# A two-phase first projection and four banks for early projections and the lift, in a decoder layer

**Trace summary.** One profiled execution on the slowest core, in us unless ns is written; L12 is line 12 of the kernel. 1 busy time (PEld: TensorE's weight loads), 2 busy tenths in 40 slices (PEclk: granted clock), 3 DMA queues, 4 the chain that ended last, 5 costly groups with the idle time before them and its releaser, 6 DMA issues.

```text
span 1154.9 us, 14610 instructions
## 1 busy us (share of the span) xinstructions
PE 1095.5 (95%) x5758; PEld 517.8 (45%) x5758; DVE 415.8 (36%) x938; ACT 174.5 (15%) x364; POOL 122.5 (11%) x108
## 2 busy tenths in 40 slices
PE   7899999999999999999999999999999999999998
PEld 6778888853333343333333333333333333333323
DVE  5773766733313233222222222222222222222223
ACT  5454664310000000000000000000000000000000
POOL 6465446300000000000000000000000000000000
PEclk9999999999999999999999999999999999999999
DMA  7954820989999999999999999999999999999996
GB/s 271 335 191 166 272 113 12 373 353 424 427 429 426 428 427 429 430 428 427 428 428 430 429 427 428 428 429 429 428 428 428 429 428 428 429 428 427 428 427 274
DMA packets 49516, 438.88 MB, mean 380 GB/s; under 512 B 6626, under 2 KB 12838, under 8 KB 24646
## 3 DMA queue, kind: packets, MB, share of 16 engines
q1 hardware_dynamic: 49430, 438.23, 91.6%
q10 hardware_dynamic: 48, 0.13, 0.1%
HBM read 437.30 MB, written 1.05 MB: 380 GB/s over the span
## 4 chain that ended last, share of the span: by engine, by line
PE 55%; DMA 37%; DVE 4%; SPq 2%; issue 1%; ACT 0%; POOL 0%; DVEq 0%; ACTq 0%
PE bank L1723 32%; DMA ring<-in_w_e_up_dram 21%; DMA ring<-in_w_e_gate_dram 15%; PE bank L1701 3%; PE bank L1742 2%; PE bank L1717 2%; PE bank L1520 1%; DMA ring<-in_w_in_dram 1%; DVE w_lo L385 1%; PE bank L1521 1%; PE bank L1522 1%; PE bank L1762 1%; DVE hT_lo L1132 1%; PE bank L1566 1%; SPq L422 1%; SPq L444 1%
## 5 line engine op out<-in xcount | busy, mean ns | idle before, releaser
L1723 PE MATMUL bank<-ring,heads 128*64 128x512 f32 x3008 | 677.0, 597 | 18.9 <-DMA ring<-in_w_e_gate_dram 16.7
L1723 PEld LDWEIGHTS bank<-ring,heads 128*64 128x64 f32 x3008 | 204.0, 136 | 425.1 <-issue 377.9
L1276 DVE TENSOR_SCALAR heads<-bank 128x512 f32<-128x512 f32 x32 | 22.1, 692 | 304.5 <-PE bank L1723 304.5
L1328 DVE TENSOR_TENSOR x<-x,bank 128x512 f32<-128x512 f32 x124 | 79.9, 684 | 133.6 <-PE bank L1742 133.6
L385 POOL TENSOR_TENSOR w_lo<-ring,w_hi 128x512 fp32r<-128x512 f32 (+2 forms) x56 | 100.3, 1813 | 62.8 <-ACT w_hi L658 62.7
L819 ACT ACTIVATE work<-bank 128x256 f32<-128x256 f32 x32 | 12.3, 385 | 497.8 <-PE bank L1755 497.8
L1742 PE MATMUL bank<-heads,work 64*128 64x512 f32 x248 | 72.2, 641 | 0.0
L1701 PE MATMUL bank<-work,xn 128*128 128x128 f32 x512 | 64.1, 280 | 0.0
L658 ACT ACTIVATE w_hi<-ring 128x512 fp32r<-128x512 f32 (+2 forms) x84 | 58.8, 729 | 22.7 <-PE bank L1405 10.8
L1701 PEld LDWEIGHTS bank<-work,xn 128*128 128x128 f32 x512 | 61.2, 196 | 0.8 <-issue 0.8
L1304 DVE COPY heads<-bank 128x512 f32<-128x512 f32 x31 | 21.4, 692 | 84.7 <-PE bank L1762 84.7
(11 more groups left out here) (300 smaller groups left out, 954.3 us busy)
## 6 DMA issues: line engine op xcount, KB each, us to landing
ring<-in_w_e_up_dram SPq DMA_DIRECT2D x63, 2048.0 KB, 33.2
ring<-in_w_e_down_dram SPq DMA_DIRECT2D x63, 2048.0 KB, 32.6
ring<-in_w_e_gate_dram SPq DMA_DIRECT2D x62, 2048.0 KB, 31.7
ring<-in_w_in_dram SPq DMA_DIRECT2D x8, 2048.0 KB, 8.4
spare<-in_w_e_gate_dram SPq DMA_DIRECT2D x2, 2048.0 KB, 15.8
ring<-in_w_out_dram SPq DMA_DIRECT2D x2, 2048.0 KB, 7.8
ring<-in_w_in_dram SPq DMA_DIRECT2D x2, 1024.0 KB, 8.1
ring<-in_w_ck_dram SPq DMA_DIRECT2D x1, 2048.0 KB, 14.5
```

Source lines behind the costliest of these rows:

```text
L1276: nc.vector.tensor_scalar(e_g, banks[1][:, :], LIMIT, None, ALU.min).then_inc(g_made, 1)
L1328: ins = nc.vector.tensor_tensor(x[:, t, 512 * h:512 * h + 512], x[:, t, 512 * h:512 * h + 512], bank67[:, j % 2, :], ALU.add)
L1723: last = mm(bank[C * half:C * half + C, :], lhs(kk), w[:, k, 512 * half:512 * half + 512], start=(kk == 0 and m == "down"), stop=(kk == KD ...
```

**Old kernel.**

| what | before |
|---|---|
| time, median of 3 | 1158.24 us (1156.83 to 1159.37) |
| the profiled execution's own time | 1156.95 us |
| its span | 1154.9 us |
| PE busy | 1095.5 us (95%) |
| DVE busy | 415.8 us (36%) |
| ACT busy | 174.5 us (15%) |
| POOL busy | 122.5 us (11%) |
| q1, the weight queue | 438.23 MB, 91.6% of 16 engines |

**Reference program.**

```python
def hybrid_layer(x, g_attn, w_in, ...):
    h = rms_norm(x, g_attn)
    proj = h @ w_in
    q_n, kv_n, gate_n, qkv_f, f_logit, merge_logit = jnp.split(proj, [S1, S2, S3, S4, S5], axis=-1)
    ...
    k_c = rms_norm(compress(kv_n[:, :, 0], pos_cmp_k, w_ck1, b_ck1, w_ck2, b_ck2), kn_cmp)
    ...
    merge = jax.nn.sigmoid(merge_logit + b_merge).reshape(B, T, 2, D_MODEL)
    y = merge[:, :, 0] * (o_nsa @ w_up_nsa) + merge[:, :, 1] * (o_fox @ w_up_fox)
    x = x + y @ w_out
    x = x + moe_ffn(rms_norm(x, g_mlp), w_router, ...)      # 32 experts, top 4
    return x
```

**Change tried.** The first two projections become `project_first`: the high-part products of both row tiles, then the low-part products of both. Projections 0 to 3 and lifts 0 to 3 have a bank each (`PROJ`, `LIFT`); later ones alternate between two. Lifts 2 and 3 of the first mixer go ahead of the loop. ScalarE makes the first tile's high part ahead of the first weight chunk's, and one UP piece earlier. VectorE takes over the low parts OUT+4 and OUT+6, makes the second tile's low part ahead of the kv chunks', and copies `hid_a` ahead of `scale_q(1)`. The diff:

```diff
--- before.py
+++ after.py
@@ -86,6 +86,8 @@
         OB = [bank67[:, 0, :], bank67[:, 1, :]]
         LAST_BANKS = [[OB, [banks[1], banks[2]]], [TB, [banks[3], banks[0]]]]
         LAST_DOWN = [banks[3], banks[0]]
+        PROJ = [banks[0], banks[1], banks[2], banks[3]] + [banks[0], banks[1]] * 4
+        LIFT = [banks[0], banks[1], banks[2], banks[3]] + [banks[0], banks[1]] * 2
         LAST_TURN = [TB[0], banks[2]]
 
 
@@ -332,7 +334,7 @@
         N_SPLIT = KD * len(SPLIT)
         MERGE, UP, OUT, N_PIECES = N_SPLIT, N_SPLIT + 16, N_SPLIT + 16 + KD, N_SPLIT + 16 + 2 * KD
 
-        LOW_BY_VECTOR = [j for j in range(N_SPLIT) if j % 2 or (j >= KD and j % KD == 6)] + [OUT + 3, OUT + 5, OUT + 7]
+        LOW_BY_VECTOR = [j for j in range(N_SPLIT) if j % 2 or (j >= KD and j % KD == 6)] + [OUT + j for j in range(3, KD)]
         LOW_BY_GPSIMD = [j for j in range(N_PIECES) if j not in LOW_BY_VECTOR]
 
         def low_of(j):
@@ -668,11 +670,10 @@
 
                 act.wait_ge(kv_lead_in, 16)
                 nc.scalar.activation(w_hi[:, k, :], view["kv"][:, k, :], ACT.Copy).then_inc(hi_made, 1)
+            keep_high_tile(0, 0)
             keep_high_lead(0)
-            keep_high_tile(0, 0)
-            keep_high_lead(1)
             keep_high_tile(0, 1)
-            for k in (2, 3):
+            for k in (1, 2, 3):
                 keep_high_lead(k)
             for k in (4, 5):
                 keep_high(k)
@@ -697,7 +698,7 @@
                 ins.then_inc(kept_a, 1)
 
             for i in range(12):
-                b, t, ps = i // 2, i % 2, PJ[i % 2]
+                b, t, ps = i // 2, i % 2, PROJ[i]
                 if t == 1 and b < 5:
                     for k in range(KD):
                         if k < KD - 1:
@@ -780,13 +781,14 @@
                                          accum_out=sums[:, m, 1:2]).then_inc(p_made, 1)
                 keep_merge(EARLY + i)
                 keep_high(MERGE + EARLY + i + 3)
+            keep_high(UP + 3)
             keep_high_o(1)
             act.dma_start(b_down, a["b_e_down"][0]).then_inc(bdown_in, 16)
 
             for c in range(KD):
                 if c:
                     act.wait_ge(up_done, c)
-                keep_high(UP + c + 3)
+                    keep_high(UP + c + 3)
                 act.wait_ge(y_made, c + 1)
                 nc.scalar.activation(yT_hi[:, c, :], yT[:, c, :], ACT.Copy).then_inc(yT_hi_made, 1)
             for kk in range(3, KD):
@@ -895,8 +897,8 @@
                     keep_low(dve, nc.vector, KD * b + k, lo_made_v)
             keep_low_tile(0)
             keep_hT_tile(R_GA, [PJ[0], PJ[1], S[0], S[1]], 0, 1)
+            keep_low_tile(1)
             keep_low_chunks(0)
-            keep_low_tile(1)
 
             dve.wait_ge(vec_turned, 1)
             step(nc.vector.tensor_copy(vcol[:, KD:R_ALL], TB[0][:, KD:R_ALL]))
@@ -914,7 +916,7 @@
             def head_scale(i, c0, n_heads, dst):
 
                 dve.wait_ge(inv_made, n_inv[0])
-                nc.vector.tensor_tensor(dst, PJ[i % 2][:, c0:c0 + n_heads * DH].rearrange("p (h d) -> p h d", d=DH),
+                nc.vector.tensor_tensor(dst, PROJ[i][:, c0:c0 + n_heads * DH].rearrange("p (h d) -> p h d", d=DH),
                                         col(rrq[:, 0:n_heads], DH), ALU.mult).then_inc(proj_read_v, 1)
 
             head_mean(0, G)
@@ -946,8 +948,8 @@
                         for g in range(G):
                             last = nc.vector.tensor_tensor(dst[:, g], tv[:, g], pcol[:, g], ALU.add)
                 last.then_inc(blk_made, 1)
+            head_scale(3, 0, G, kw_tok[:, 1])
             make_blocks(0)
-            head_scale(3, 0, G, kw_tok[:, 1])
             make_blocks(1)
 
             dve.wait_ge(gates_kept, 2)
@@ -966,18 +968,19 @@
 
                 dve.wait_ge(inv_made, n_inv[0])
                 for u in range(G):
-                    last = nc.vector.tensor_tensor(q_tok[:, t, :, u, :], PJ[t][:, 256 * u:256 * u + 256].rearrange("p (i d) -> p i d", d=DH),
+                    last = nc.vector.tensor_tensor(q_tok[:, t, :, u, :], PROJ[4 + t][:, 256 * u:256 * u + 256].rearrange("p (i d) -> p i d", d=DH),
                                                    col(rrq[:, 4 * u:4 * u + 4], DH), ALU.mult)
                 last.then_inc(proj_read_v, 1)
             head_mean(4, HN)
             keep_low_chunks(3, (1,))
             scale_q(0)
-            keep_low_chunks(3, (3, 5, 6, 7))
+            keep_low_chunks(3, (3, 5))
             head_mean(5, HN)
-            scale_q(1)
-
+            keep_low_chunks(3, (6, 7))
             dve.wait_ge(hid_done, 1)
             nc.vector.tensor_copy(hid_a, S[0][:, 0:P]).then_inc(hid_rows, 1)
+            scale_q(1)
+
             head_mean(6, HF)
             keep_low_chunks(4, (1,))
             head_scale(6, 0, HF, fk_tok[:, 0, :, 0:DH])
@@ -1134,7 +1137,7 @@
             dve.wait_ge(merge_made, 16)
             for c in range(KD):
                 dve.wait_ge(up_done, c + 1)
-                ps = PJ[c % 2]
+                ps = LIFT[c]
                 step(nc.vector.scalar_tensor_tensor(out=yT[:, c, :], in0=mergeT[:, c, :], scalar=1.0, in1=ps[:, 0:T],
                                                     op0=ALU.add, op1=ALU.mult))
                 step(nc.vector.scalar_tensor_tensor(out=tmp_up, in0=mergeT[:, KD + c, :], scalar=1.0, in1=ps[:, T:2 * T],
@@ -1154,12 +1157,14 @@
                 last = nc.vector.tensor_copy(e_sel[:, e, :].rearrange("p (h s) -> p h s", h=2),
                                              sel_cols[:, :, e:e + 1].to_broadcast([P, 2, C]))
                 last.then_inc(sel_ready, 1)
+            keep_low(dve, nc.vector, OUT + 4, lo_made_v)
             keep_low(dve, nc.vector, OUT + 5, lo_made_v)
             dve.wait_ge(bias_hi_made, 1)
             for m in range(2):
                 nc.vector.scalar_tensor_tensor(out=bias_parts[:, m, :], in0=bias_hi[:, m, :], scalar=less_hi[:, 0:1],
                                                in1=e_bias[:, m, :], op0=ALU.mult, op1=ALU.add).then_inc(bias_made, 1)
                 dve.wait_ge(bias_made, m + 1)
+            keep_low(dve, nc.vector, OUT + 6, lo_made_v)
             keep_low(dve, nc.vector, OUT + 7, lo_made_v)
 
             def add_out(t, h):
@@ -1379,19 +1384,16 @@
                 turn_rows(xn, t, [PJ[0], PJ[1], S[0], S[1]])
             def project(i, name, n):
 
-                ps, t = PJ[i % 2], i % 2
-                if i >= 2:
-                    pe.wait_ge(proj_read_a, i - 1)
-                    pe.wait_ge(proj_read_v, min(i - 1, 10))
-                elif i == 1:
-                    pe.wait_ge(hT_lo_made, 4)
+                ps, t = PROJ[i], i % 2
+                if i >= 4:
+                    before_it = i - 3 if i < 6 else i - 1
+                    pe.wait_ge(proj_read_a, before_it)
+                    pe.wait_ge(proj_read_v, min(before_it, 10))
                 b, q = i // 2, slice(P * t, P * t + P)
                 if t == 0:
 
                     for k in range(KD):
                         pe.wait_ge(hi_made, KD * b + k + 1)
-                        if i == 0:
-                            pe.wait_ge(hT_lo_made, k // 4 + 1)
                         for h in (hT_hi, hT_lo):
                             mm(ps[:, 0:n], h[:, k, q], w_hi[:, k, 0:n], start=(k == 0 and h is hT_hi), stop=False)
                     for k in range(KD):
@@ -1427,11 +1429,25 @@
                             last = nc.tensor.transpose(TB[n % 2][0:DE, 256 * h + P * t:256 * h + P * t + P],
                                                        src[:, t, h0 + h, :], ident[:, :])
                 last.then_inc(turned, 1)
-            project(0, "kv", 512)
+            def project_first():
+
+                for t in range(NT):
+                    for k in range(KD):
+                        pe.wait_ge(hi_made, k + 1)
+                        pe.wait_ge(hT_lo_made, 2 * t + k // 4 + 1)
+                        for h in (hT_hi, hT_lo):
+                            mm(PROJ[t][:, :], h[:, k, P * t:P * t + P], w_hi[:, k, :], start=(k == 0 and h is hT_hi), stop=False)
+                for t in range(NT):
+                    for k in range(KD):
+                        pe.wait_ge(*low_of(k))
+                        last = mm(PROJ[t][:, :], hT_hi[:, k, P * t:P * t + P], w_lo[:, k, :], start=False, stop=(k == KD - 1))
+                        if t == 1 and k < KD - 1:
+                            last.then_inc(chunk_used, 1)
+                    last.then_inc(proj_done, 1)
+            project_first()
             pe.wait_ge(vec_in, 16 * 12)
             pe.wait_ge(gain_kept, 1)
             nc.tensor.transpose(TB[0][:, 0:R_ALL], vrow[:, :], ident[0:R_ALL, 0:R_ALL]).then_inc(vec_turned, 1)
-            project(1, "kv", 512)
             project(2, "kw", 288)
 
             pe.wait_ge(vec_kept, 1)
@@ -1448,6 +1464,8 @@
             project(5, "q", 512)
 
             pe.wait_ge(blk_made, 2)
+            pe.wait_ge(proj_read_a, 4)
```

(15 more changed lines are left out.)

**Outcome.** About level: a run takes 0.37% less time than it did.

The changed kernel took 1154.26 us (median of 6 runs, 1151.62 to 1155.90) against 1158.17 us (6 runs) beside it: a ratio of 0.9963, 95% interval 0.9952 to 0.9974, or 3.9 us less.

What follows compares the result with a forecast made beforehand. TensorE's time before the DMA-bound expert stream was taken to count: 2.0 us early plus 3.2 us in lift and output projection gave 5.2 us, 1158.24 to 1153.0 us, range 1149.0 to 1156.6.

Steps and rivals of the forecast that it cites:

- The stream moves with what is ahead of it: Expert weight stream, last 920 us: its end should move one for one with the end of the output projection.
- The early part: Opening up to the fk projection: of some 4 us saved, 2.0 us kept, the rest lost waiting for fk weights.
- the main one named: Chief source of the early 2.0 us: TensorE's 1.6 us wait at L1462 for the turn of the hidden rows.
- the two-phase projection: First projection in the opening: two phases remove about 1.5 us of small gaps, mostly lost waiting for the fk weights.
- the four banks: Early projections: four banks remove TensorE's 1.2 us wait for the read of a shared bank (L1403).
- the wait of 1.6 us at the turn of the hidden rows: Opening, L1462: the earlier copy of the hidden rows removes TensorE's 1.6 us wait.
- The lift: Lift stretch ahead of the output projection: 2.0 us wait filled, 1.8 us of low clock regained, 1.3 us taken off.
- The first term: Lift: the 2.0 us wait for oT_lo is filled with lifts 2 and 3.
- The second had the right cause: Lift: the low clock after the wait goes; 0.91 over 20 us, about 3.6 us at half speed, 1.8 us lost.
- The term for GpSimd: Lift: GpSimd, busy 14.29 of 20 us with low parts, then holds TensorE back; 1.3 us taken off.
- The low parts of the output projection: Output projection: two low parts moved from GpSimd to VectorE save the 0.7 us wait at L1633.
- The way to a slower kernel: Later kw high parts and VectorE's longer low-part list each add 2 to 3 us: 1159 us; slower 0.05, within 0.2% 0.15.

**Why the prediction was right, and where it was off.**

The main cause: TensorE's path ahead of the expert stream got shorter in three places, by 1.5 us up to the second half of the fk projection, 1.5 us in the lift and 1.2 us in the output projection, 4.2 us together in the trace, and the stream of weights behind it moved as a whole. Measured were 3.9 us; forecast were 5.2 us, 1153.0 us. Put back one at a time, VectorE's order around the second q projection, the lift and the two low parts of the output projection raised the median time by 1.8, 2.5 and 0.8 us. These don't add up to 3.9 us: the lift put back had a wait of 1.0 us in it that before did not have, and the 0.8 us are within the noise of the times.

**The stream moves with what is ahead of it: held.** The loads that the output projection releases were issued at 224.24 us instead of 228.44, and from the next round of loads to the end it took 909.32 us against 908.85.

**The early part, forecast 2.0 us: 1.5 us, for another reason than the main one named.** The forecast said that the landing of the fk weights takes most of what is saved before it; it does, though TensorE doesn't wait for the weights themselves: the chain goes from their landing over VectorE's low parts of fk, the mean and the scaling of q. The weights are issued at 38.07 us, and before at 38.12, and with the two-phase first projection and the four early banks put back together the kernel took 1154.64 us, against 1154.26. But one step missed: that the two-phase projection saves about 1.5 us and loses it in that wait. The saving came and was gone sooner. The kw projection starts at 23.74 us instead of 25.46, but q starts later, at 34.42 instead of 33.56. ScalarE's timeline shows why. Before, a kw chunk is turned into its high part each time TensorE leaves one; the first and the last of eight:

```profile
20.89 0.45 ACT L658 ACTIVATE w_hi<-ring 128x288 fp32r<-128x288 f32 x1 [0.66 <-PE bank L1405]
...
25.66 0.45 ACT L658 ACTIVATE w_hi<-ring 128x288 fp32r<-128x288 f32 x1 [0.23 <-PE bank L1405]
```

In the changed kernel all eight start behind the second phase:

```profile
22.95 2.79 ACT L660 ACTIVATE w_hi<-ring 128x288 fp32r<-128x288 f32 x8
```

GpSimd's low parts of kw start later with them, and TensorE waits 1.2 us for those in the new kernel. So the saving was given back before fk landed. What TensorE still gained by then, 0.5 us, came from the four banks, as forecast: the second half of q no longer waits 1.2 us for a shared bank and starts at 40.01 us instead of 40.52.

The second misread step is the wait of 1.6 us at the turn of the hidden rows, which was to vanish with an earlier copy. It did, but TensorE then waited 0.9 us for the scaled q in the bank it needed next. Before, the copy ended only 0.2 us behind the scaled q, so the copy was the last of two; what counts is when q is scaled. By these rows an earlier copy alone would have saved some 0.2 us (an estimate, not run), so that the forecast came near here is in part luck. VectorE's timeline, before:

```profile
50.29 3.89 DVE L385 TENSOR_TENSOR w_lo<-ring,w_hi 128x512 fp32r<-128x512 f32 x4
54.10 0.68 DVE L909 TENSOR_REDUCE small<-work 128x8 f32<-128x512 f32 x1
...
56.73 0.76 DVE L969 TENSOR_TENSOR ring<-bank,small 128x256 f32<-128x256 f32 x2 [1.75 <-POOL small L600]
57.40 0.28 DVE L980 COPY ring<-bank 128x128 f32<-128x128 f32 x1
```

and after:

```profile
52.05 0.68 DVE L911 TENSOR_REDUCE small<-work 128x8 f32<-128x512 f32 x1
...
53.22 1.29 DVE L387 TENSOR_TENSOR w_lo<-ring,w_hi 128x512 fp32r<-128x512 f32 x2
54.43 0.28 DVE L981 COPY ring<-bank 128x128 f32<-128x128 f32 x1
55.42 0.76 DVE L971 TENSOR_TENSOR ring<-bank,small 128x256 f32<-128x256 f32 x2 [0.72 <-POOL small L602]
```

The mean of q now comes ahead of the last two low parts, so that GpSimd's inverse root runs beside them. From fk's first high part to the second half of its projection it takes 9.48 us instead of 10.80; with VectorE's old order alone put back, 11.27 us and 1156.02 us in all. That is 1.3 of the 1.5 us; the other 0.2 us is fk's first high part, at 46.85 us instead of 47.04, which is less than it differs between executions (46.14 to 47.66 us in the eight profiles). The order alone, with the other early parts put back, made it 9.76 us.

**The lift, forecast 2.0 + 1.8 - 1.3 = 2.5 us: 1.5 us.** The first term held: the wait of 2.0 us for the low part of the attention output is filled with two lifts. The second had the right cause and was read too large: the clock over 180 to 200 us is 1.00 instead of 0.91, but before the change 16 products ran at half clock, in 3.38 us where as many take 1.9 us at the full clock, so it was worth 1.5 and not 1.8 us. With the lift's banks and order put back both the wait and the low clock returned and the kernel took 1156.72 us. The term for GpSimd was too small: TensorE waits 1.74 us in one piece ahead of lift 4 (2.02 us from the product before the wait to the one behind it, instead of 0.12), where 1.3 us were taken off for all of it. A gain of 2.1 us between the last values and the lift behind them and 1.5 us of clock, less these 1.9 us, make 1.7 us; the whole stretch from the last values to the output projection fell by 1.5 us, from 24.17 to 22.66 us. Making lift 4's high part sooner took that wait away and brought 2.2 us of waits for VectorE's merged chunks instead: TensorE has run ahead of both engines, so a wait filled there is in large part a wait moved.

**The low parts of the output projection, forecast 0.7 us: 1.2 us.** The direction was right; the size was read from TensorE's one wait alone. From the output projection's start to the loads it took 22.95 us instead of 24.13; with the two low parts alone back on GpSimd, 24.05 us. But the wait that comes with them is not the one of before. Before, TensorE waits 0.7 us for the fourth low part, which VectorE made behind its last two low parts of yT, and those took 5.09 us next to two low parts on GpSimd:

```profile
207.02 5.09 DVE L1132 TENSOR_TENSOR hT_lo<-heads,hT_hi 128x256 fp32r<-128x256 f32 x2
...
213.39 0.47 PE L1633 MATMUL bank<-w_hi,hT_hi 128*128 128x512 f32 x1 [0.73 <-DVE w_lo L385]
```

In the changed kernel the two low parts of yT take 0.88 us, and they take 0.88 us as well with the two low parts of the output projection back on GpSimd: in both they start behind GpSimd's third low part, in the changed kernel at 206.14 us, when that ended at 205.82. Which part of the change brought this is not shown. With the two back on GpSimd, TensorE waits later, for the eighth and last low part, which VectorE made behind two bias instructions next to GpSimd:

```profile
213.85 3.68 DVE L1163 SCALAR_TENSOR_TENSOR bias_parts<-oT_hi,less_hi,heads 128x512 fp32r<-128x512 f32 x2
...
218.84 0.50 PE L1653 MATMUL bank<-w_hi,hT_hi 128*128 128x512 f32 x1 [0.88 <-DVE w_lo L387]
```

In the changed kernel the two bias instructions take 1.53 us. So the wait of 0.7 us that the forecast named went without this move; the move is worth its 1.1 us by a wait that would have come in its place. The Trainium skill's page "SBUF — State Buffer", section "Who interferes with whom", states that a VectorE instruction with two SBUF inputs contends with a GpSimd instruction that reads SBUF; the trace agrees: before the change such a subtraction took 1.40 us at 188.67 us, beside GpSimd, and 0.42 us at 205.31 us, with GpSimd idle.

**The way to a slower kernel** named later high parts of kw and a longer list of low parts on VectorE. The first came, 0.86 us at the start of q instead of 2 to 3 us, and the bank that is no longer waited for made up for it; the second made no wait.

**What to carry to other kernels.**

Ask of each saving which arrival stands behind it: here 1.7 us gained at the second projection were gone by the third, and whatever was left met what follows the landing of one transfer, issued at 38.1 us in both kernels. When two results release the same engine, read both: here the second came only 0.2 us ahead of the last and was the next limit. Work on one engine can cost time on another: with two low parts back on GpSimd, VectorE's two bias instructions took 3.68 us instead of 1.53. And a wait that returns when a part is put back can be another wait than the one of before; compare where it stands.

**What the runs showed of the hardware that was not expected.**

TensorE's clock fell to half (1.2 of 2.4 GHz) for a few microseconds at places that differ between executions where the kernels don't differ. The same stretch, in the changed kernel and in the one with the lift put back (PEclk third from the end):

```profile
88.00:92.00 4.00, 4.00 (x19) 3.33 (x18) 3.25 (x11) 0.42 (x1) 0.00 (x0) 1.00 0.00 0
```

```profile
88.00:92.00 4.00, 4.00 (x12) 3.07 (x12) 3.28 (x14) 0.42 (x1) 0.00 (x0) 0.59 0.07 26
```

It cost the second kernel 1.6 us (123.91 against 122.30 us from the second half of fk to the last values), and 4.75 us in the one with VectorE's old order (127.05). The same shows around the router. Before, the low clock lies on the gather ahead of the first expert:

```profile
236.00:240.00 4.00, 4.00 (x27) 4.00 (x27) 3.14 (x19) 0.00 (x0) 0.00 (x0) 0.69 1.06 444
```

In the changed kernel it lies ahead of that, on products that only fill a wait:

```profile
228.00:232.00 4.00, 4.00 (x24) 4.00 (x23) 3.01 (x16) 3.48 (x4) 0.00 (x0) 0.58 1.00 426
```

The gather's 16 products take 1.95 us instead of 3.58, 1.63 us less, which covers the 1.27 us that the profiled executions gain beyond the 4.20 us: from the loads that the output projection releases to the next ones it takes 16.34 us instead of 17.61. The other six profiles bear this out, though their code in this stretch is that of the changed kernel: 17.27 and 17.30 us in the two where the low clock lay on the gather, 16.33 to 16.38 us in the three where it lay ahead of it, 15.97 us in the one without it. So the 1.27 us can't be counted as a gain of the change. With such stretches one profile can't tell a gain of 1 us by its span: they have to be compared one by one, and the times of the changed kernel and its variants spread over 4 to 8 us each.
